# Hybrid decoder layer on eight cores: gates stored apart, rows turned two steps ahead, scores in two banks, last convolution tap on ScalarE

## Chip, cores, metric

One Trainium2 chip (trn2), all 8 cores, each running the same program on its own share of the data: core c takes batch c // 2 and, of that sequence, half of the query blocks of 256 tokens. There is no exchange between cores. The metric is the device time of the slowest core in microseconds (us), median over runs.

## What is computed

From the reference, one layer on x of (4, 4096, 1024):

```python
proj = jnp.einsum('btd,dc->btc', x, w_in)            # 3592 columns
q_dn, k_dn, v_dn, z_dn, b_dn, a_dn, q_mb, k_mb, v_mb = jnp.split(proj, ...)
qkv  = silu(causal_depthwise_conv(concat([q, k, v]), conv_w))   # 4 taps
y_dn = gated_deltanet(...)   # chunks of 64: (I + A)^-1, then a recurrence over the state
y_mb = moba_attention(...)   # own block of 256 plus the 3 best earlier ones, 4 heads of 128
h    = layer_norm(ALPHA * x + concat([y_dn, y_mb]) @ w_out)
gates = top-1 group, top-2 expert in it (16 experts, width 256)
x    = layer_norm(ALPHA * h + sum_e gates[:, e] * swiglu_e(h))
```

## The kernel before

Each core runs five programs one after the other, with a barrier of all its engines between them. In each, every engine (TensorE `pe`, ScalarE `act`, VectorE `dve`, GpSimd `pool`, SyncE `sp`) works through a list of its own, strictly in order; `wait_ge(signal, key)` holds its next instruction until another engine's instruction of that key is done. So a late operation holds all that stands behind it on its engine.

1. **Projection** (`build_proj`): 8 groups of 512 tokens, 26 units in each. A unit is 8 matmuls into one of 4 PSUM banks (`bank(s % PB)`), which `act` empties: `kd`, `vd`, `qd` (the DeltaNet inputs, to be convolved) into `RAW`, `km`, `qm` (attention, to be rotated) into `RB`. `dve` convolves `RAW` into `AC` with one `ts` (tap 0) and three `stt` (taps 1 to 3), `act` takes SiLU of `AC` two units later. `dve` also multiplies the rotated half (`TB`, written over `yT`), sums keys for the block means (`kmf`, `kmb`) and picks blocks (`gG`, `gSB`). `pool` copies the 3 columns of halo and adds the rotation.
2. **Scalars** (`build_scalars`): decays and norms, 20 us.
3. **Rounds** (`build_rounds`): 36 rounds over 32 tiles of 128 tokens, each round written out in `ROUND`. `a*` squares the chunk matrix A and builds the inverse Z up to A^8, `b*` finishes the inverse of the tile before (with A^16, and A^32 made by `b0` into `A32`) and joins the two chunks of a tile, `c*` is the recurrence, `n*` the norm, `dec` makes the next decay matrices (`argB`, `argG` by `pool`; `DB`, `EG`, `DG` by `act`). At each `t` stands a turn of attention: 288 units (`AUNITS`) over 9 turns a round. A unit v puts its scores into bank 6, `act` takes their exponential into `PT[v % 3]`, and unit v + 1's place on `pe` holds first the scores of v + 1, which wait for `pt` of v, and then the product of v with the values (bank 7). Bank 3 serves `A32`, `Td` and `Zoff`.
4. **Output** (`build_output`): 16 tiles. `pe` multiplies by w_out (`mix`), `dve` adds x (`res`) and takes moments, `act` normalizes one step later (`nrm`), `pool` applies scale and shift (`g`, `h`), `pe` transposes h three steps later, and router logits follow in the fourth. After each fourth tile `route(b)` on `dve` computes gates and places; gates go into columns 1024 to 1027 of the tile's row buffer `HR` (12 buffers of 1152 columns), and `sp` stores the whole row of 4608 B to `s_h`, nine steps after `mix` of the tile. `pool` scatters token numbers of 4 B to `s_id`, and when all have landed it gathers `idt`, from which come the list of rows (`ids`) and of weights (`wu`). The same queue of `sp` loads x (`xt`, 3 buffers) and the first experts' weights.
5. **Experts** (`build_experts`): 19 tiles of 128 rows, 4 experts each, 76 steps. `pool` gathers rows (`X`) and weights (`we`; a tile whose weights are already there skips them). `act` casts rows to `Xb`, `pe` turns them, `act` brings the turned rows to `xT`; then per step gate and up product (`gu`), `sg` on `act`, `he` on `dve`, a turn, `heT` on `act`, and the down product (`d`). Once a tile `act` also runs Ln, Exp and `nrm` of a finished tile, with a table load before and after.

Of the kernel before, what the change touches and what calls it, by code (L numbers as in the profile page):

```python
# [6 lines left out]
AF = mybir.ActivationFunctionType  # L7
# [6 lines left out]
D = 1024  # L14
T = 4096
TOWN = 2048
# [112 lines left out]
def declare_dram(nc, C):  # L129
# [29 lines left out]
    C.s_h = nc.dram_tensor('s_h', [TOWN, ROW], F32).ap()  # L159
# [134 lines left out]
def build_proj(nc, C, es, tab):  # L294
# [49 lines left out]
    with nc.Block() as block:  # L344
# [81 lines left out]
        def _(e):  # L426
            act = Eng(e)
            for s in range(N + L_SS + 1):
                if s < N:
# [4 lines left out]
                    if kind in CONV:  # L434
# [6 lines left out]
                        dst = R[:, 0:259] if kind == 'qd' else R[:, 3:515]  # L441
                        evac.inc(act.act(dst, bk[:, 0:n], AF.Copy), 'ev', u)
# [34 lines left out]
        def _(e):  # L477
# [11 lines left out]
            for s in range(N + L_SS + 1):  # L489
                if s < N and UNITS[s][1] in CONV:  # L490
# [9 lines left out]
                    if c >= 3:  # L500
                        dve.wait_ge(evac, 'silu', CONVS[c - 3])
                    dve.wait_ge(evac, 'ev', u)
                    vec.inc(dve.ts(A_[:, 0:n], R[:, 0:n], tap(0), ALU.mult), 'c0', u)
                    for k in range(1, 4):
                        dve.wait_ge(vec, 'c%d' % (k - 1), u)
                        vec.inc(dve.stt(A_[:, 0:n], R[:, k:k + n], tap(k), A_[:, 0:n], ALU.mult, ALU.add), 'conv' if k == 3 else 'c%d' % k, u)
# [246 lines left out]
def attention_units():  # L753
# [7 lines left out]
ROUND = ['a0', 't', 'b0', 'c0', 't', 'a1', 't', 'b1', 'fin', 'a2', 't', 'b2', 'c1', 't', 'a3', 't', 'b3', 'n1', 'dec', 'a4', 't', 'b4', 'n2',  # L761
         't', 'a5', 'b5', 'n3', 'c2', 't']
# [4 lines left out]
def round_items():  # L767
# [4 lines left out]
    for r in range(NROUND):  # L772
        for s in ROUND:
            if s == 't':
                turn += 1
                while u < min(NA, turn * NA // TURNS):
                    yield ('att', u)
                    if u > 0 and AUNITS[u - 1][2] == 2 * AUNITS[u - 1][0] + 1:
                        ready.append(u - 1)
                    u += 1  # L780
# [35 lines left out]
def build_rounds(nc, C, es, tab):  # L816
# [23 lines left out]
    A32 = sb('A32', [128, NH, 128], BF16)  # L840
# [19 lines left out]
    PT = many('PT', 3, [128, 512], BF16)  # L860
# [10 lines left out]
    with nc.Block() as block:  # L871
        @block.tensor
        def _(e):
# [21 lines left out]
            def inverse_step(t, k, bk):  # L895

                p = t % 2
                a = A32 if k == 5 else Al[p][k % 2]
# [8 lines left out]
            for i, (kind, v) in enumerate(ITEMS):  # L907
                if kind == 'att':
                    if v < NA:
# [12 lines left out]
                    if v > 0:  # L922
                        u = v - 1
                        j, h, n = AUNITS[u]
                        if n == 0 and u > 0:
                            pe.wait_ge(vec, 'ytk', u - 1)
                        pe.wait_ge(evac, 'pt', u)
                        for qt in range(2):
                            for kt in range(2):
                                ins = pe.mm(bank(7)[:, qt * 256:qt * 256 + 129], PT[u % 3][:, kt * 256 + qt * 128:kt * 256 + (qt + 1) * 128],  # L930
                                            C.vaug[:, 2 * n + kt, h, :], n == 0 and qt == 0 and kt == 0, n == 2 * j + 1 and qt == 1 and kt == 1,
                                            skip_group_check=True)
                        products.inc(ins, 'pv', u)
# [37 lines left out]
                elif kind == 'b0':  # L971
                    t, p = v, v % 2
                    pe.wait_ge(evac, 'A', t, 4)
                    pe.wait_ge(vec, 'B', t, 4)
                    if t > 0:
                        pe.wait_ge(vec, 'Zoff', t - 1)
                    for h in range(NH):
                        ins = pe.mm(b4(3)[:, h, :], Bl[p][0][:, h, :], Al[p][0][:, h, :], True, True)
                    products.inc(ins, 'A32', t)
# [3 lines left out]
                elif kind == 'b1':  # L983
                    pe.wait_ge(evac, 'A32', v)
                    inverse_step(v, 5, 4)
                elif kind == 'b2':
                    t = v
                    pe.wait_ge(vec, 'Yd', t)
                    for h in range(NH):
                        ins = pe.tr(bank_bf(3)[0:64, h * 128:(h + 1) * 128], Yd[t % 2][:, h, 0:64], C.ident_bf[:])  # L990
                    products.inc(ins, 'Td', t)
                elif kind == 'b3':
# [5 lines left out]
                elif kind == 'b4':  # L998
                    t = v
                    pe.wait_ge(evac, 'M1', t)  # L1000
                    for h in range(NH):
                        ins = pe.mm(bank(3)[:, h * 64:(h + 1) * 64], M1n[:, h, :], Yd[t % 2][:, h, 64:128], True, True)
                    products.inc(ins, 'Zoff', t)
                elif kind == 'b5':
# [52 lines left out]
        def _(e):  # L1057
            act = Eng(e)
            for i, (kind, v) in enumerate(ITEMS):
                t, p = (v, v % 2) if kind != 'fin' else (0, 0)  # L1060
                if kind == 'att' and v < NA:
                    if v >= 3:
                        act.wait_ge(products, 'pv', v - 3)
                    act.wait_ge(products, 'scores', v)
                    evac.inc(act.act(PT[v % 3][:], bank(6), AF.Exp, scale=SCALE), 'pt', v)
# [29 lines left out]
                elif kind == 'b0':  # L1095
                    act.wait_ge(products, 'A32', t)
                    if t >= 1:
                        act.wait_ge(products, 'Z', t - 1, 5)
                    evac.inc(act.act(A32[:], b4(3), AF.Copy), 'A32', t)
                elif kind == 'b2':  # L1100
# [5 lines left out]
                    evac.inc(act.act(Td[0:64], h4(bank_bf(3)[0:64, 0:512])[:, :, 0:64], AF.Copy), 'Td', t)  # L1106
                elif kind == 'b3':
# [6 lines left out]
                elif kind == 'b5':  # L1114
# [24 lines left out]
        def _(e):  # L1139
            dve = Eng(e)  # L1140
            for i, (kind, v) in enumerate(ITEMS):
                t, p = (v, v % 2) if kind != 'fin' else (0, 0)
                if kind == 'att':
                    u = v - 1
                    if u in AN:
# [48 lines left out]
                elif kind == 'b1':  # L1194
                    if t < 2:
# [758 lines left out]
```

## Time and profile before

| what | us |
|---|---|
| three runs | 1647.63, 1666.26, 1695.13; median 1666.26 |
| profiled execution, its own time | 1657.46 |
| its span, core 1, the slowest | 1655.9 |
| the other cores' spans | 1604.0 to 1649.9 |
| TensorE busy, core 1 | 1164.7 (70%) |
| VectorE busy | 960.2 (58%) |
| ScalarE busy | 802.7 (48%) |
| GpSimd busy | 722.2 (44%) |

The stages of core 1 by their first and last instructions: loads 0 to 37, projection to 463, scalars to 483, rounds to 1034, output (last instruction of its tail at 1294) to 1295, experts to the end. A wait is written as who waited, for whom, us in total, times, and the longest. "Idle before" an instruction is its engine's idle time just ahead of it, with what ended it. Since the stages are parted by barriers, what one of them gives back shortens the whole by as much on the same core.

### The profile page before, as it was taken

To read this page: it belongs to the slowest core of one execution; us is meant where nothing else is said; L and a number is where in the kernel's file an instruction comes from. 1 tells how busy PE (TensorE), PEld (TensorE's weight loads), DVE (VectorE), ACT (ScalarE), POOL (GpSimd) and SP (SyncE) were. 2 spreads that over 40 slices of the span, in tenths; PEclk is the share of its full clock that TensorE was granted. 3 is DMA by queue.
4 is the path that set the end of the run, shared out by engine and by line. 5 is a ranking of instruction groups with operands and counts; after the bars stand their busy time and mean duration, and the time that the engine had idled before them with its cause. 6 is when DMAs were issued, how large, how long until landed. Compare 5 with 4: busy or idle time off the path is not lost. (4 is left out here: it accounts for less than half of the span.)

```text
span 1655.9 us, 26240 instructions; the slowest of 8 cores (1604.0 to 1655.9 us)
## 1 busy us (share of the span) xinstructions
PE 1164.7 (70%) x9952; PEld 760.1 (46%) x9952; DVE 960.2 (58%) x1908; ACT 802.7 (48%) x1501; POOL 722.2 (44%) x825
## 2 busy tenths in 40 slices
PE   1878898898847777777777776676350486767684
PEld 0444444444436666676667665354250132323232
DVE  0788888888835666666676664474250243434344
ACT  0444444444447777777777775221110253536354
POOL 2445545445445545556565561356140232324241
PEclk9999999999869999999999999788655698989797
DMA  9954435552355654543446210777959115251510
GB/s 153 159 110 95 87 76 105 98 95 60 66 86 81 93 77 81 91 76 74 77 79 92 58 30 2 251 154 63 109 67 47 45 51 199 60 206 62 192 50 29
DMA packets 120350, 152.60 MB, mean 92 GB/s; under 512 B 59677, under 2 KB 93598, under 8 KB 118688
## 3 DMA queue, kind: packets, MB, share of 16 engines
q0 software_dynamic: 39616, 80.04, 25.1%
q1 hardware_dynamic: 80608, 70.89, 23.8%
q8 instruction: 79, 1.29, 0.3%
q14 instruction: 47, 0.39, 0.1%
HBM read 265.98 MB, written 59.42 MB: 197 GB/s over the span
## 5 line engine op out<-in xcount | busy, mean ns | idle before, releaser
L86 PE MATMUL ps<-yT,W 128*128 128x512 bf16 (+2 forms) x1280 | 250.3, 350 | 41.0 <-DMA W<-w_mix 41.0
L103 DVE SCALAR_TENSOR_TENSOR AC<-RAW,cw,AC 128x512 f32<-128x512 f32 (+1 forms) x288 | 252.6, 877 | 10.2
L86 PE MATMUL ps<-qT,kT 128*128 128x256 bf16 x576 | 149.6, 285 | 104.8 <-ACT PT L92 103.2
L86 PE MATMUL ps<-we,xT 128*128 128x512 bf16 x608 | 164.4, 420 | 83.3 <-DMA we<-s_we,wu 48.2
L92 ACT ACTIVATE PT<-ps 128x512 bf16<-128x512 f32 x288 | 171.1, 594 | 54.5 <-PE ps L86 52.2
L86 PEld LDWEIGHTS ps<-yT,W 128*128 128x128 bf16 x1280 | 121.1, 100 | 129.8 <-DMA W<-w_mix 36.7
L1880 POOL DMA_INDIRECT we<-s_we,wu x76 | 78.1, 1027 | 209.9 <-PE ps L86 185.9
L106 DVE CAST B<-ps 128x512 bf16<-128x512 f32 x128 | 88.1, 688 | 122.7 <-PE ps L86 122.5
L86 PEld LDWEIGHTS ps<-we,xT 128*128 128x128 bf16 x608 | 59.0, 105 | 175.8 <-DMA we<-s_we,wu 47.6
L103 DVE SCALAR_TENSOR_TENSOR he<-sg,X,ps 128x256 bf16<-128x256 f32 x76 | 35.8, 471 | 178.4 <-ACT sg L92 178.4
L86 PE MATMUL ps<-biasT,ident_bf 128*128 128x256 bf16 x512 | 132.0, 283 | 0.0
L92 ACT ACTIVATE A<-ps 128x512 bf16<-128x512 f32 (+1 forms) x192 | 114.2, 595 | 15.0 <-PE ps L86 12.0
L86 PE MATMUL ps<-vaug,PT 128*128 128x129 bf16 x1152 | 117.1, 226 | 2.5 <-DVE ytk L95 1.9
L86 PEld LDWEIGHTS ps<-qT,kT 128*128 128x128 bf16 x576 | 58.0, 101 | 128.1 <-ACT PT L92 122.9
L92 ACT ACTIVATE OUT<-AC 128x512 bf16<-128x512 f32 (+1 forms) x96 | 53.5, 558 | 117.3 <-DVE AC L103 117.2
L92 ACT ACTIVATE sg<-ps 128x256 f32<-128x256 f32 x76 | 29.2, 384 | 163.8 <-PE ps L86 163.6
L86 PE MATMUL ps<-W,yT 128*128 128x512 bf16 (+1 forms) x640 | 106.1, 312 | 0.0
L86 PEld LDWEIGHTS ps<-vaug,PT 128*128 128x128 bf16 x1152 | 92.2, 101 | 12.9 <-DVE ytk L95 4.1
L95 POOL TENSOR_TENSOR Z<-ic,Bd 64x256 bf16<-64x256 bf16 x64 | 50.3, 785 | 102.9 <-PE ps L86 55.1
L99 DVE TENSOR_SCALAR AC<-RAW,cw 128x512 f32<-128x512 f32 (+1 forms) x96 | 45.7, 477 | 82.3 <-ACT RAW L92 56.3
L92 ACT ACTIVATE RAW<-ps 128x512 f32<-128x512 f32 (+1 forms) x96 | 50.3, 524 | 81.0 <-PE ps L86 80.9
L92 ACT ACT_TABLE_LOAD x42 | 53.9, 1283 | 69.0 <-PEq L1712 61.1
(275 smaller groups left out, 2769.2 us busy)
## 6 DMA issues: line engine op xcount, KB each, us to landing
s_we<-w_e POOLq DMA_DIRECT2D x48, 512.0 KB, 6.6
s_h<-HR SPq DMA_DIRECT2D x16, 576.0 KB, 29.3
yT<-xT POOLq DMA_DIRECT2D x8, 1024.0 KB, 14.6
Pbc<-s_P SPq DMA_DIRECT2D x32, 256.0 KB, 5.6
xt<-x_own SPq DMA_DIRECT2D x16, 512.0 KB, 6.7
we<-s_we SPq DMA_DIRECT2D x12, 512.0 KB, 6.9
W<-w_mix POOLq DMA_DIRECT2D x4, 1280.0 KB, 51.2
s_k<-OUT SPq DMA_DIRECT2D x32, 128.0 KB, 2.4
```

Of the source, the lines that this page charges most:

```text
L86: return self.put(self.e.matmul(out, lhsT=lhsT, rhs=rhs, start=start, stop=stop, **k))
L92: return self.put(self.e.activation(out=out, in_=in_, func=func, **k))
L95: return self.put(self.e.tensor_tensor(out=out, in0=in0, in1=in1, op=op))
L99: return self.put(self.e.tensor_scalar(out=out, in0=in0, scalar1=s1, scalar2=None, op0=op0))
L103: return self.put(self.e.scalar_tensor_tensor(out=out, in0=in0, scalar=scalar, in1=in1, op0=op0, op1=op1))
L106: return self.put(self.e.tensor_copy(out=out, in_=in_))
L1880: ld_w[x].inc(e.indirect_dma_start(out=C.we[:, x, :], out_offset=None, in_=C.s_we, in_offset=bass.IndirectOffsetOnAxis(ap=C.wu[:, i, x:x + ...
```

## The change

- **Convolution**: `act` copies the unit out of PSUM as before, and ahead of that copy multiplies the same PSUM columns by tap 3 into `AC`. `dve` drops its `ts`; its three `stt` now add taps 0 to 2.
- **Rounds**: `A32` and its copy are gone. `b1` multiplies Z by A^16 into `T1` (copied by `dve`), `b2` multiplies by A^16 once more; so the b steps are seven. All of them use bank 4, and bank 3 becomes a second bank of scores. On `pe` an attention turn now first takes the product with the values of unit v - 2, then the scores of v, which wait for `pt` of v - 2. `PT` has 4 buffers. The b steps have other places in `ROUND`; the turns are still 9.
- **Output**: rows are 1024 columns (4096 B), in 5 buffers. `sp` stores tile q's row three steps after `mix` of it, as soon as `h` is there and ahead of the load of `xt` for step q + 3. Gates go to a tensor `GR`, by one `tt` for a batch of four tiles, and to `s_g` in rows of 16 columns (64 B), one store for a batch, issued right behind the store of row 4b + 5.
- **Experts**: a second gather brings each tile's gates (`XG`). The turn of tile i's rows and its copy to `xT` stand two steps earlier (k = 4i - 2), the cast `Xb` two steps earlier still than it was.

```diff
@@ build_proj, scalar
+                        m = 256 if kind == 'qd' else 512
+                        act.wait_ge(ld_k['cw'], 0)
+                        if c >= 3:
+                            act.wait_ge(evac, 'silu', CONVS[c - 3])
+                        act.act(AC[c % 3][:, 0:m], bk[:, n - m:n], AF.Identity, scale=cw[:, i, TAPCOL[kind], 3:4])
                         evac.inc(act.act(dst, bk[:, 0:n], AF.Copy), 'ev', u)
@@ build_proj, vector
-                    vec.inc(dve.ts(A_[:, 0:n], R[:, 0:n], tap(0), ALU.mult), 'c0', u)
-                    for k in range(1, 4):
+                    for k in range(3):
...
@@ rounds
-ROUND = ['a0', 't', 'b0', 'c0', 't', 'a1', 't', 'b1', 'fin', 'a2', 't', 'b2', 'c1', 't', 'a3', 't', 'b3', 'n1', 'dec', 'a4', 't', 'b4', 'n2',
-         't', 'a5', 'b5', 'n3', 'c2', 't']
+ROUND = ['a0', 't', 'b0', 'c0', 't', 'a1', 'b1', 't', 'fin', 'b2', 'a2', 't', 'b3', 'c1', 't', 'a3', 'b4', 't', 'n1', 'dec', 'b5', 'a4', 't', 'n2',
+         't', 'a5', 'b6', 'n3', 'c2', 't']
...
+                    for u in ([v - 2] if 2 <= v < NA else [NA - 2, NA - 1] if v == NA else []):
...
+                        products.inc(ins, 'pv', u)
                     if v < NA:
...
-                        if v > 0:
-                            pe.wait_ge(evac, 'pt', v - 1)
+                        if v > 1:
+                            pe.wait_ge(evac, 'pt', v - 2)
                         for kt in range(2):
-                            out = bank(6)[:, kt * 256:(kt + 1) * 256]
+                            out = bank(3 + 3 * (v % 2))[:, kt * 256:(kt + 1) * 256]
...
                 elif kind == 'b1':
+                    pe.wait_ge(vec, 'Z', t, 4)
+                    for h in range(NH):
+                        ins = pe.mm(bank(4)[:, h * 64:(h + 1) * 64], Al[p][0][:, h, :], Z[p][0][:, h, :], True, True)
+                    products.inc(ins, 'T1', t)
...
-                elif kind == 'b0':
-                    act.wait_ge(products, 'A32', t)
-                    evac.inc(act.act(A32[:], b4(3), AF.Copy), 'A32', t)
...
+                    vec.inc(dve.copy(T1[:], h4(bank(4)[:, 0:256])), 'T1', t)
@@ output, vector and sync
-                for j in range(4):
-                    H = HR[(4 * b + j) % NHR]
-                    vec.inc(dve.ts(H[:, D:D + 4], GT[:, j, :], s4['den'][:, j:j + 1], ALU.mult), 'row', b, j)
+                vec.inc(dve.tt(GR[:, 4 * b:4 * b + 4, 0:4], GT[:], w4(s4['den'][:]), ALU.mult), 'gates', b)
...
-            for t in range(1, N + 10):
-                q = t - 10
-                if q >= 0:
+            for t in range(1, N + 5):
+                q = t - 3
+                if 0 <= q < N:
                     sp.wait_ge(pol, 'h', q)
-                    sp.wait_ge(vec, 'row', q // 4, q % 4)
                     st_h[q % NHR].inc(sp.dma(C.s_h[q * 128:(q + 1) * 128, :], HR[q % NHR][:]), q)
+                if q % 4 == 1 and q > 4:
+                    b = q // 4 - 1
+                    sp.wait_ge(vec, 'gates', b)
+                    st_g.inc(sp.dma(C.s_g[b * 512:(b + 1) * 512, :].rearrange("(t p) g -> p t g", p=128), GR[:, 4 * b:4 * b + 4, :]), b)
                 if t >= N:
                     continue
@@ experts
+    TURN = {max(0, 4 * i - 2): i for i in range(NTILE)}
...
-            for s in range(-3, N + 6):
-                if (s + 3) % 4 == 0 and 0 <= (s + 3) // 4 < NTILE:
-                    i = (s + 3) // 4
+            for s in range(-5, N + 6):
+                if (s + 5) % 4 == 0 and 0 <= (s + 5) // 4 < NTILE:
+                    i = (s + 5) // 4
                     act.wait_ge(ld_x[i % NX], i)
...
-                if 0 <= k < N and S[k][1] == 0:
-                    i = S[k][0]
+                if k in TURN:
+                    i = TURN[k]
...
+                ld_g[i % NX].inc(e.indirect_dma_start(out=XG[i % NX][:], out_offset=None, in_=C.s_g,
```

## Rows read from the trace of the kernel before

**Rows 1.** The cores: span and mean granted TensorE clock.

```profile
core 1: 1655.9 us, clock 0.881
core 7: 1604.0 us, clock 0.890
```

**Rows 2.** Stages of core 1: length, busy us (instructions), clock, DMA share, GB/s.

```profile
37.00:463.00 426.00, 360.69 (x2256) 187.77 (x2254) 362.33 (x609) 182.62 (x377) 201.19 (x301) 0.93 0.52 95
483.00:1030.00 547.00, 423.13 (x5800) 374.73 (x5797) 345.64 (x726) 405.05 (x747) 294.54 (x328) 0.95 0.43 72
1295.00:1656.00 361.00, 249.93 (x1216) 110.21 (x1216) 139.69 (x234) 167.76 (x285) 116.39 (x114) 0.87 0.31 102
```

**Rows 3.** Waits of TensorE in the projection, 37 to 463 us.

```profile
PE ps L86 <- DVE yT L95: 27.1, 10, 3.3
PE ps L86 <- DVE kmb L99: 19.4, 8, 2.5
```

**Rows 4.** Groups of the projection, from the page (busy, mean ns, idle before).

```profile
L99 DVE TENSOR_SCALAR AC<-RAW,cw 128x512 f32<-128x512 f32 (+1 forms) x96 | 45.7, 477 | 82.3 <-ACT RAW L92 56.3
L92 ACT ACTIVATE RAW<-ps 128x512 f32<-128x512 f32 (+1 forms) x96 | 50.3, 524 | 81.0 <-PE ps L86 80.9
```

**Rows 5.** Waits in the rounds, 483 to 1030 us.

```profile
PE ps L86 <- ACT PT L92: 103.6, 109, 4.2
ACT PT L92 <- PE ps L86: 52.2, 136, 1.1
```

**Rows 6.** Groups in the rounds, by shape.

```profile
L92 ACT ACTIVATE A<-ps 128x512 bf16<-128x512 f32 x160 | 95.3, 596 | 13.4 <-PE ps L86 12.0
L95 DVE TENSOR_TENSOR Z<-ps,Z 128x256 bf16<-128x256 f32 x128 | 52.9, 413 | 1.1 <-PE ps L86 1.1
```

**Rows 7.** Timeline in one round: ScalarE, then TensorE.

```profile
702.79 0.63 ACT L92 ACTIVATE DG<-argG 128x512 f32<-128x512 f32 x1 [0.57 <-POOL argG L1275]
...
704.59 0.40 PE L86 MATMUL ps<-qT,kT 128*128 128x256 bf16 x1 [3.44 <-ACT PT L92]
```

**Rows 8.** DMA issues in the output stage: count, KB each, median us to landing.

```profile
s_h<-HR SPq DMA_DIRECT2D x16, 576.0 KB, 29.3
xt<-x_own SPq DMA_DIRECT2D x16, 512.0 KB, 6.7
s_id<-moe,posu POOLq DMA_INDIRECT x16, 36.8
```

**Rows 9.** Timeline of the output stage's end, GpSimd and VectorE.

```profile
1229.57 0.24 DVE L95 TENSOR_TENSOR rL<-ps,rb 128x80 f32<-128x80 f32 x1 [6.81 <-PE ps L86]
...
1291.01 1.20 POOL L1673 DMA_INDIRECT idt<-s_id,rowu  x1 [48.57 <-issue]
```

**Rows 10.** Groups in the output tiles, 1052 to 1222 us; then two steps of SyncE.

```profile
L95 POOL TENSOR_TENSOR HR<-HR,g 128x1024 f32<-128x1024 f32 x16 | 37.7, 2354 | 98.9 <-ACT HR L92 98.9
...
L103 DVE SCALAR_TENSOR_TENSOR HR<-xt,ps 128x512 f32<-128x512 f32 x32 | 21.7, 686 | 77.3 <-DMA xt<-x_own 43.1 <-PE ps L86 17.7 <-DMA moe<-c_moe 16.4
...
L92 ACT ACTIVATE HR<-HR,sm 128x1024 f32<-128x1024 f32 x16 | 19.7, 1234 | 8.1 <-DVE sm L103 7.9
...
1072.20 0.33 SPq L113 DMA_DIRECT2D xt<-x_own  x1
...
1078.72 0.33 SPq L113 DMA_DIRECT2D xt<-x_own  x1
```

**Rows 11.** Waits of VectorE and TensorE: output tiles 1052 to 1222 us, experts from 1295 us.

```profile
DVE HR L103 <- DMA xt<-x_own: 43.1, 3, 27.9
...
PE ps L86 <- ACT xT L92: 35.1, 16, 2.8
```

**Rows 12.** Timeline of the first expert tile.

```profile
1303.68 1.00 POOL L1873 DMA_INDIRECT X<-s_h,ids  x1 [0.27 <-issue]
1306.12 6.30 PE L86 MATMUL ps<-we,xT 128*128 128x512 bf16 x16 [1.12 <-ACT xT L92]
...
1313.00 1.06 ACT L92 ACTIVATE Xb<-X 128x1024 bf16<-128x1024 f32 x1
```

More of the change, by code:

```diff
@@ L908, in _ @@
                 if kind == 'att':
+                    for u in ([v - 2] if 2 <= v < NA else [NA - 2, NA - 1] if v == NA else []):
+                        j, h, n = AUNITS[u]
+                        if n == 0 and u > 0:
+                            pe.wait_ge(vec, 'ytk', u - 1)
+                        pe.wait_ge(evac, 'pt', u)
+                        for qt in range(2):
+                            for kt in range(2):
+                                ins = pe.mm(bank(7)[:, qt * 256:qt * 256 + 129], PT[u % 4][:, kt * 256 + qt * 128:kt * 256 + (qt + 1) * 128],
+                                            C.vaug[:, 2 * n + kt, h, :], n == 0 and qt == 0 and kt == 0, n == 2 * j + 1 and qt == 1 and kt == 1,
+                                            skip_group_check=True)
+                        products.inc(ins, 'pv', u)
                     if v < NA:
@@ L921, in _ @@
                         products.inc(ins, 'scores', v)
[L922 to L933, printed above, removed]
                 elif kind == 'a0':
@@ L983, in _ @@
                 elif kind == 'b1':
-                    pe.wait_ge(evac, 'A32', v)
-                    inverse_step(v, 5, 4)
-                elif kind == 'b2':
+                    t, p = v, v % 2
+                    pe.wait_ge(vec, 'Z', t, 4)
+                    for h in range(NH):
+                        ins = pe.mm(bank(4)[:, h * 64:(h + 1) * 64], Al[p][0][:, h, :], Z[p][0][:, h, :], True, True)
+                    products.inc(ins, 'T1', t)
+                elif kind == 'b2':
+                    t, p = v, v % 2
+                    pe.wait_ge(vec, 'T1', t)
+                    for h in range(NH):
+                        ins = pe.mm(bank(4)[:, h * 64:(h + 1) * 64], Al[p][0][:, h, :], T1[:, h, :], True, True)
+                    products.inc(ins, 'Z', t, 5)
+                elif kind == 'b3':
                     t = v
@@ L1001, in _ @@
                     for h in range(NH):
-                        ins = pe.mm(bank(3)[:, h * 64:(h + 1) * 64], M1n[:, h, :], Yd[t % 2][:, h, 64:128], True, True)
+                        ins = pe.mm(bank(4)[:, h * 64:(h + 1) * 64], M1n[:, h, :], Yd[t % 2][:, h, 64:128], True, True)
                     products.inc(ins, 'Zoff', t)
-                elif kind == 'b5':
+                elif kind == 'b6':
                     t, p = v, v % 2
@@ L1143, in _ @@
                 if kind == 'att':
-                    u = v - 1
-                    if u in AN:
+                    for u in ([v - 2] if v < NA else [NA - 2, NA - 1]):
+                        if u not in AN:
+                            continue
                         a = AN[u]
@@ L1194, in _ @@
                 elif kind == 'b1':
+                    dve.wait_ge(products, 'T1', t)
+                    vec.inc(dve.copy(T1[:], h4(bank(4)[:, 0:256])), 'T1', t)
+                elif kind == 'b2':
                     if t < 2:
@@ L1203, in _ @@
                     vec.inc(ins, 'Yd', t)
-                elif kind == 'b4':
+                elif kind == 'b5':
                     dve.wait_ge(products, 'Zoff', t)
-                    vec.inc(dve.copy(Yd[p][0:64, :, 64:128], h4(bank(3)[0:64, 0:256])), 'Zoff', t)
+                    vec.inc(dve.copy(Yd[p][0:64, :, 64:128], h4(bank(4)[0:64, 0:256])), 'Zoff', t)
                 elif kind == 'c0':
@@ L1346 @@
 NTILE = 19
-ROW = 1152
+GCOLS = 16
 NX = 6
@@ L1565, in _ @@
             vec.inc(dve.memset(idt[:], FAR), 'idt0')
[L1566 to L1568 removed]
+            vec.inc(dve.memset(GR[:], 0.0), 'gr0')
+            dve.wait_ge(vec, 'gr0')
             dve.wait_ge(ld['moe'], 0)
@@ L1733, in build_experts @@
     ld_w = [sig('e_w%d' % i, 16) for i in range(4)]
+    ld_g = [sig('e_g%d' % i, 16) for i in range(NX)]
     st_o = [sig('e_o%d' % i, 16) for i in range(NX)]
```

73 lines of the change are left out of this document (35 added, 38 removed).

## Prediction

> **What bounds the kernel now.** I read the cores first, then the stages, then in each stage who waited for whom, and the timeline where a wait was long.
>
> The cores differ by 3% at nearly one clock [rows 1]. They do the same work, so the difference is in waits, and the slowest core sets the time. The profiled execution took 1657.46 us, its span 1655.9 us, so 1.6 us lie around the span; it is 8.8 us below the median of the three runs. The sum below is made against the span.
>
> In the projection TensorE and VectorE are busy 361 and 362 of 426 us, about 85% each, ScalarE 183 [rows 2]. TensorE's long waits there are for VectorE, which comes late with the rotated half and with the block means, 46.5 us together [rows 3]. VectorE is the engine to relieve, ScalarE the one with room.
>
> In the rounds TensorE is busy 423 and ScalarE 405 of 547 us [rows 2], and each waits for the other: TensorE 103.6 us for `PT`, ScalarE 52.2 us for scores [rows 5]. The timeline shows the dear kind of wait: ScalarE works through `DB`, `EG` and `DG` in order, the exponential stands behind them, and TensorE, which may not start the next scores before it, idles 3.44 us; its first matmul then runs at 0.40 us, at the lower of its two clocks [rows 7]. So one bank of scores ties two engines in lock-step, and the bound is this tie, not an engine.
>
> In the output stage no engine is the bound. Stores of rows take 29.3 us to land and scatters 36.8 [rows 8]. After the last scatters GpSimd waits 48.6 us before it may gather `idt` [rows 9]; all other engines are done by then. VectorE loses 43.1 us to late loads of x [rows 11]. By the code the stores come in bunches: a row is complete only after `route`, so four become free at once, and the last four only when the router is done.
>
> In the experts TensorE waits 35.1 us, in 16 of 19 tiles, for `xT`, which stands on ScalarE behind Ln, Exp, `nrm` and two table loads [rows 11].
>
> **The projection.** Removed from VectorE: 96 `ts`, 45.7 us [rows 4]. Added to ScalarE: 96 multiplications out of PSUM in the shapes of the copy to `RAW`, so 50.3 us more [rows 4], to some 233 of 426. The first `stt` begins later by that multiplication (0.52 us) and earlier by the `ts` it no longer follows (0.48 us): even. What is gained is not 45.7 us of VectorE but what TensorE no longer waits for: at most the 46.5 us of [rows 3]; at least nothing, if the copy of each unit, now 0.52 us later, holds banks and `RB` as long. VectorE's load falls from 362 to 316 us, which is well under TensorE's 361, and three more banks stand ahead of a late copy, so I take three quarters of the upper end, rounded up: -36 us.
>
> **The rounds.** ScalarE loses 32 copies of `A32`, 596 ns each [rows 6]: -19 us. VectorE gains 32 copies of 128x256 out of PSUM, at most 413 ns each as the sum of that shape takes [rows 6]: +13 us, beside 201 us in which it is idle, so nothing on the path. On TensorE products of 64 columns replace products of 128: a gain of a few tenths of a us a round. Scores now wait for `pt` two units back. Long waits come with `EG` and `DG`, that is with 16 of the 32 tiles: 16 x 3.44 = 55 us at most. The other 93 share 48.6 us, 0.52 each, less than the one exponential by which the second bank sets them ahead, and go. The long ones don't go whole: while ScalarE is in `dec`, TensorE runs one unit further and stops at the next thing it needs, the copy of A for `a5`, which stands behind `dec` too; I take half. New waits: `b5` stands one turn behind `b4`, with a copy (M1n) between; some 0.4 us in each of 32 rounds, 13 us. So TensorE's 103.6 us shrink to half of the long ones (27) plus 13 plus what ScalarE then holds back. ScalarE has 405 - 19 = 386 us of work and keeps its other waits (547 - 405 - 52 = 90 us), which makes 476; TensorE has 423 + 40 = 463 plus its other waits, 20. With both so near each other neither is met exactly: 492, -55 us. Bounds: -104 if all of [rows 5] went, and -10 if only part of the copies does.
>
> **The output stage.** Its tail first. Rows leave three steps after `mix`, so when the last scatters are issued no row is left to store: the 48.6 us fall to one landing, 6.7 us if it is that of x [rows 8]. The 43.1 us of late loads go for the same reason. Together 85 us. Against it stands a new wait. On `sp` the load of x for tile t now stands behind `h` of tile t - 3, and behind it the load of weights. `nrm` of tile t comes on VectorE behind the sums of tile t + 1, so there is a ring over two tiles: load 6.7 us [rows 8], two sums of 0.69 us and two moments taken as long, with the small ones 3; `nrm` 1.2; two passes on GpSimd of 2.35; issues 0.7 [rows 10]: 16.3 us for two tiles, 8.2 a tile, where SyncE's steps were 6.5 us [rows 10]. Over 13 tiles that is 22 us. For tiles 8 and 12 the load also stands behind the gates of `route`: one landing each, 13 us together. 85 - 35 = 50 us. The small operations of the end (from 1229.6 us on [rows 9]) stay. Bounds: -85 without the new waits, and 0 if stores land as late as now. The nearest row for a single store is the load of x, 512 KB in rows of the new size, at 6.7 us; so I take -50 us.
>
> The gates' store is 512 pieces of 64 B a batch, which nothing before has; the nearest row is the scatter, 128 pieces of 4 B, 36.8 us when it stands among row stores [rows 8]. Only the last one is awaited, beside the last scatters, so it costs between nothing and 37 us; with the queue empty I take nothing. The Trainium skill (DMA: Bandwidth & Descriptors, Specifications) says that below 512 B the DMA engines read, modify and write; by that rule the gates are a cost that the wide rows did not have, and each store of them would delay the rows around it. How it would end is the second rival below.
>
> **The experts.** `xT` two steps ahead removes the 35.1 us [rows 11]. `Xb` now stands one step behind the issue of its gather, where it stood three behind, and in front of `sg` and `heT`; a wait of 1 to 2 us in ScalarE for a tile, beside TensorE's work now that `gu` is ready: I put 0.3 us a tile on the path, 6 us. At the start `Xb` of tile 1 stands in front of `xT` of tile 0. The gather of tile 1 is issued at 1303.68 and its rows were there by 1313.0, when `Xb` began without a wait; the first `gu` began at 1306.12 [rows 12]. So it may slip by up to 9 us; half, since later weights then wait for nothing: 5. The second gather costs GpSimd 19 issues of 1.0 us, in a stage where it is busy 116 of 361 us [rows 2]. -35 + 11 = -24 us; bounds -35 and +5.
>
> **Sum.** 36 + 55 + 50 + 24 = 165 us off 1655.9, and 1.6 around it: 1492; I say 1490.
>
> **Rivals.**
> 1. *The stores stay slow.* If it isn't the bunches that make them slow but the amount (8.4 MB a core remain of 9.4), the tail and the loads keep most of their waits: the output stage gives 10 us, not 50. 1530. For it: the scatters are late too, on another queue, so more than one queue's order is at work. Against: in the projection 95 GB/s went on beside the work, with stores in it, and TensorE's waits there are for VectorE [rows 2, 3].
> 2. *Small pieces or stuck stores hold the loads of x* (slower). In the new order each load of x stands right behind a row store on the same queue, and tile t + 3 starts with it. One load took 27.9 us [rows 11]. If that were the rule for the 13 loads that stand behind a store, 13 x (27.9 - 6.7) = 276 us more; with the other stages' 115 off: 1819. It decides from about 115 + 50 = 165 us, 13 us a load. The same skill page (Back-pressure in remote DMA) says that stalled writes stall the engine's other queues; the trace agrees in that scatters on GpSimd's queue land as late as rows on SyncE's [rows 8].
> 3. *ScalarE becomes the bound.* 50 us more in the projection in front of every evacuation, and the rounds held at its own order: projection -10, rounds -25. 1546.
> 4. *1 and 3 together*: 10 + 25 + 10 + 24 = 69 us, 1588; and if the experts' late start eats their gain and the waits of the rounds only move, 1635 or more, no change.
> 5. *Better*: loads of x land in 3 us and the rounds give 80: 1440.
>
> **How the numbers follow.** My forecast 0.50, rival 1 0.20, rival 3 0.13, rival 4 0.06 in its first form and 0.03 as no change, rival 5 0.05, rival 2 0.03. 2% is about what a measurement of this kernel can tell from no change; from the median that is below 1633 or above 1700. Faster 0.94, same 0.03, slower 0.03. The forecast's own range is 1455 to 1525; with rivals 1 and 3 the range for 8 in 10 is 1445 to 1560.
>
> **What would show it.** In the profile after: in the projection VectorE's `ts` gone, ScalarE near 233 us, TensorE's waits for yT and kmb under 15 us together. In the rounds a stage of about 492 us and under 40 us of waits for `PT`, some waits for A or M1n in their place. In the output stage rows landing in under 10 us, `idt` gathered within 10 us of the last scatter, steps of 8 us and waits for x at tiles 8 and 12; cores within 1% of each other. In the experts no wait for `xT`, a late first `gu`, ScalarE waiting for X before `Xb`. The prediction is wrong if stores still land in 20 us or more, or if ScalarE's waits in the rounds stay above 150 us.

## The result and the profile after

| | before | after | both (experiment) | scatter64 (experiment) |
|---|---|---|---|---|
| median us | 1673.34 (4 runs) | 1600.65 (4 runs) | 1508.40 (4 runs) | 1511.46 (1 run) |
| lowest to highest | 1647.63 to 1695.13 | 1588.82 to 1609.65 | 1507.41 to 1529.02 | |
| ratio to before, 95% | | 0.9644 (0.9574 to 0.9715) | 0.9039 (0.8994 to 0.9084) | |

In some executions the cores of one die show a lower granted clock and the time is some per cent longer: medians and ranges include them, ratios and differences leave them out.

The change saves 3.6%, some 60 us, where 165 were forecast. The time is outside the range. It lies between the two forms of rival 4, but by chance: that rival has ScalarE as the bound in projection and rounds, which gave 25 and 47 us and not its 10 and 25. By the same count the kernel before took 1656.95, 1659.62 and 1668.53 us in the three sets of runs of this document, so a difference of some 10 us between kernels of different sets is not read here.

First the cores and the stages of core 1, the slowest, after the change (length, then busy us of each engine with its instructions, clock, DMA share, GB/s).

```profile
core 1: 1606.4 us, clock 0.880
...
core 4: 1565.5 us, clock 0.892
```

```profile
37.00:438.00 401.00, 352.21 (x2256) 185.59 (x2256) 317.30 (x513) 233.30 (x474) 210.76 (x301) 0.95 0.54 101
...
458.00:962.00 504.00, 401.40 (x5802) 349.40 (x5800) 360.16 (x764) 378.13 (x717) 294.27 (x328) 0.97 0.42 78
962.00:1253.00 291.00, 131.90 (x650) 86.06 (x650) 99.12 (x285) 37.23 (x73) 92.79 (x51) 0.64 0.58 95
1253.00:1606.00 353.00, 246.79 (x1216) 107.60 (x1216) 140.36 (x240) 169.63 (x285) 135.73 (x133) 0.87 0.32 102
```

The lines answer to [rows 2]. The projection took 401 us where it took 426, the rounds 504 for 551, the experts 353 for 361. (The stretch of the rounds in [rows 2], 483 to 1030, ends four us before the stage does; the output stage of before begins at 1034.45. TensorE is busy 423.7 us in the 551.) Only the output stage grew: 291 us, with TensorE busy 132. Its length can be read more sharply as the time from the issue of the first load of `wout` to the first gather of `X`, on each core:

| output stage, us | lowest core | median | highest core |
|---|---|---|---|
| before | 218.3 | 231.8 | 265.8 |
| after | 280.9 | 287.3 | 293.0 |

The forecast was 50 us less; it became 55 us more at the median and 30 more on core 1 (262.8 to 293.0). This step decides the case, so its traces come next. Groups and DMA issues of the page after the change, which answer to [rows 8] and to `HR<-xt` in [rows 10], with VectorE's wait for x, which answers to [rows 11]:

```profile
L103 DVE SCALAR_TENSOR_TENSOR HR<-xt,ps 128x512 f32<-128x512 f32 x32 | 20.6, 682 | 139.9 <-DMA xt<-x_own 116.2
...
xt<-x_own SPq DMA_DIRECT2D x16, 512.0 KB, 7.5
s_h<-HR SPq DMA_DIRECT2D x16, 512.0 KB, 9.8
...
DVE HR L103 <- DMA xt<-x_own: 116.2, 11, 45.3
```

The median row store lands in 9.8 us where it took 29.3, as the change meant. Yet VectorE waits 116.2 us for x where it waited 43.1 (111.6 to 128.9 over the eight cores, for 26.2 to 46.4). The timeline shows what stands there. GpSimd's queue, the last batch of scatters and what follows:

```profile
1219.04 0.97 POOL L1669 DMA_INDIRECT s_id<-moe,posu  x1 [13.70 <-DVE cc L109]
...
1222.75 0.97 POOL L1669 DMA_INDIRECT s_id<-moe,posu  x1 [0.27 <-issue]
1249.19 1.20 POOL L1677 DMA_INDIRECT idt<-s_id,rowu  x1 [25.47 <-issue]
1255.38 1.05 POOL L1889 DMA_INDIRECT X<-s_h,ids  x1 [5.00 <-DVE X L109]
```

The wait before `idt` fell from 48.57 [rows 9] to 25.47 us, not to one landing. Over the cores it fell less: in the kernel before only cores 0 and 1 wait that long, the other six 23.9 to 28.0 us; after the change all eight wait 21.4 to 25.6. The same wait of before on its core 0 and core 7:

```profile
1290.65 1.20 POOL L1673 DMA_INDIRECT idt<-s_id,rowu  x1 [52.83 <-issue]
...
1241.75 1.20 POOL L1673 DMA_INDIRECT idt<-s_id,rowu  x1 [23.89 <-issue]
```

And in slices of 10 us around the first batch, whose four scatters go out from 1055.5 us on (columns as above):

```profile
1042.00:1052.00 10.00, 9.10 (x60) 6.07 (x58) 5.36 (x11) 2.11 (x4) 1.43 (x1) 0.96 0.82 260
1052.00:1062.00 10.00, 10.00 (x58) 6.50 (x58) 1.51 (x4) 2.11 (x4) 8.93 (x7) 0.83 0.56 60
1062.00:1072.00 10.00, 2.54 (x12) 0.97 (x10) 0.00 (x0) 0.00 (x0) 3.08 (x2) 0.73 0.96 25
1072.00:1082.00 10.00, 0.00 (x0) 0.00 (x0) 0.00 (x0) 0.00 (x0) 0.00 (x0) 0.50 0.93 22
1082.00:1092.00 10.00, 0.00 (x0) 0.00 (x0) 0.00 (x0) 0.00 (x0) 0.00 (x0) 0.50 0.89 21
1092.00:1102.00 10.00, 0.00 (x0) 0.00 (x0) 3.12 (x7) 0.36 (x2) 0.00 (x0) 0.50 0.74 185
```

Ahead of the scatters the DMA engines move 260 GB/s at a busy share of 0.82. Behind them they are as busy (0.96, 0.93, 0.89) and move 25, 22 and 21 GB/s. For 20 us no engine of the core works at all. After the second batch there is such a stretch again, shorter (1162 to 1172 us, 0.99 at 41 GB/s). After the last one, with no load or store left, the engines of the core and the DMA engines are idle together. This is what the prediction had not read: it saw late stores and late scatters together and took the bunches of stores for the cause.

### The profile page after: what moved, and what is told of

Read it like the earlier page. It is cut to its first block and busy times, and to the rows that moved or that the text cites. A ratio compares the mean times of both kernels' runs of the same rounds, so it can differ in the third digit from the quotient of the medians.

```text
span 1606.4 us, 26289 instructions; the slowest of 8 cores (1565.5 to 1606.4 us)
## 1 busy us (share of the span) xinstructions
PE 1137.8 (71%) x9952; PEld 732.5 (46%) x9952; DVE 923.9 (58%) x1827; ACT 826.2 (51%) x1565; POOL 751.1 (47%) x844
## 5 line engine op out<-in xcount | busy, mean ns | idle before, releaser
L86 PE MATMUL ps<-we,xT 128*128 128x512 bf16 x608 | 159.3, 410 | 70.8 <-DMA we<-s_we,wu 59.5
L1898 POOL DMA_INDIRECT we<-s_we,wu x76 | 78.2, 1030 | 173.1 <-PE ps L86 123.6
L86 PE MATMUL ps<-qT,kT 128*128 128x256 bf16 x576 | 144.6, 277 | 0.0
L103 DVE SCALAR_TENSOR_TENSOR he<-sg,XG,ps 128x256 bf16<-128x256 f32 x76 | 36.4, 478 | 165.5 <-ACT sg L92 151.5
L95 POOL TENSOR_TENSOR HR<-HR,g 128x1024 f32<-128x1024 f32 x16 | 37.6, 2351 | 150.6 <-ACT HR L92 150.6
L103 DVE SCALAR_TENSOR_TENSOR HR<-xt,ps 128x512 f32<-128x512 f32 x32 | 20.6, 682 | 139.9 <-DMA xt<-x_own 116.2
L92 ACT ACTIVATE A<-ps 128x512 bf16<-128x512 f32 (+1 forms) x160 | 94.8, 592 | 5.5 <-PE ps L86 4.1
L92 ACT ACT_TABLE_LOAD x42 | 53.9, 1283 | 84.6 <-PE ps L86 40.6
L92 ACT ACTIVATE sm<-mv,eps 128x1 f32<-128x1 f32 x16 | 4.7, 294 | 170.6 <-DVE sm L103 138.2
L92 ACT ACTIVATE AC<-ps,cw 128x512 f32<-128x512 f32 (+1 forms) x96 | 59.0, 615 | 56.5 <-PE ps L86 56.3
L86 PEld LDWEIGHTS ps<-vaug,PT 128*128 128x128 bf16 x1152 | 77.3, 99 | 16.1 <-ACT A L92 4.5
L86 PE MATMUL ps<-we,heT 128*128 128x512 bf16 x304 | 83.8, 402 | 0.0
```

What stands on the lines that cost most here:

```text
L86: return self.put(self.e.matmul(out, lhsT=lhsT, rhs=rhs, start=start, stop=stop, **k))
L92: return self.put(self.e.activation(out=out, in_=in_, func=func, **k))
L95: return self.put(self.e.tensor_tensor(out=out, in0=in0, in1=in1, op=op))
L103: return self.put(self.e.scalar_tensor_tensor(out=out, in0=in0, scalar=scalar, in1=in1, op0=op0, op1=op1))
L1898: ld_w[x].inc(e.indirect_dma_start(out=C.we[:, x, :], out_offset=None, in_=C.s_we, in_offset=bass.IndirectOffsetOnAxis(ap=C.wu[:, i, x:x + ...
```

## The experiments

Theory S: the scatters of token numbers, 128 pieces of 4 B each, hold the DMA engines and with them loads and stores. Theory G: the new gates' store of 64-B pieces does it (512 pieces a batch). Theory L: the new order on SyncE's queue does it, each load of x behind a row store.

**late_scatter**: the 16 scatters behind the last tile.

```diff
-                t = step - 5
-                if 0 <= t < N and t % 4 == 3:
-                    b = t // 4
-                    ... 4 scatters, posu[b % 2]
+            for b in range(4):
+                ... 4 scatters, posu[b]
             pool.wait_ge(sc_i[0], 2, 3)
```

> The changed kernel, with all 16 scatters of token numbers (4-byte pieces) issued by GpSimd after its last tile instead of after each batch of four tiles; four buffers of places instead of two. Row stores, gates and loads stand where the change put them. Theory S (the scatters among row stores stall the memory; in the changed kernel each of the three long stretches without work begins within 10 us of the first scatters of a batch): the stretches go, VectorE's wait for x in the output stage falls from 116 us to under 25, the stage from 291 us to about 200, the whole to about 1515. Theory G (the 64-byte pieces of the gates' stores do it) and theory L (each load of x stands behind h and a row store, and that alone costs it): no change in the wait or the stage, 1600, within 10.

Measured: 1535.22 us (1533.40 to 1543.48), ratio to before 0.9211 (0.9110 to 0.9312), 65 us under the kernel after. The output stage is 220.6 us at the median of the cores for 287.3. The long stretches without work among the tiles are gone, and the row store lands in 2.9 us. S had asked for more: 1515 us, a stage of 200 and under 25 us of waits for x. VectorE still waits 43.5 us, in ten pieces of at most 8.0 (43.5 to 50.1 over the cores), so part of what S was charged with is something else:

```profile
DVE HR L103 <- DMA xt<-x_own: 43.5, 10, 8.0
```

The last scatters now stand with nearly nothing beside them, and still GpSimd waits before `idt`. From the timeline of its slowest core, with two slices of that wait:

```profile
1162.72 0.97 POOL L1665 DMA_INDIRECT s_id<-moe,posu  x1 [0.30 <-issue]
1194.98 1.20 POOL L1673 DMA_INDIRECT idt<-s_id,rowu  x1 [31.29 <-issue]
...
1172.00:1182.00 10.00, 0.00 (x0) 0.00 (x0) 0.00 (x0) 0.00 (x0) 0.00 (x0) 0.50 0.00 0
1182.00:1192.00 10.00, 0.00 (x0) 0.00 (x0) 0.00 (x0) 0.00 (x0) 0.00 (x0) 0.50 0.00 0
```

So a scatter is slow by itself, not only among stores: 31.3 us here, 17.6 to 31.3 over the cores. The trace shows the DMA engines idle in that time. What it shows as busy behind the scatters of the kernel after are thus the loads and stores that stand beside them, not the scatters.

**gates_late**: the four gates' stores behind the last row.

```diff
-                if q % 4 == 1 and q > 4:
-                    b = q // 4 - 1
-                    sp.wait_ge(vec, 'gates', b)
-                    st_g.inc(sp.dma(C.s_g[...], GR[:, 4 * b:4 * b + 4, :]), b)
+            for b in range(4):    # behind the loop
+                sp.wait_ge(vec, 'gates', b)
+                st_g.inc(sp.dma(C.s_g[...], GR[:, 4 * b:4 * b + 4, :]), b)
```

> The changed kernel, with the four stores of gates (64-byte pieces) all issued at the end of the stage instead of one per batch; so no load of x stands behind the router either. Theory G: the long stretches go, the output stage falls to about 200 us. Theory S: they stay, each behind a batch of scatters; the stage gives back at most the two landings behind the router, 10 to 15 us of 291.

Measured in one run: 1572.94 us, 28 under the median after; output stage 271.4 us. The stretches without work stay, behind the scatters, and VectorE still waits 96.2 us for x, so G does not explain them:

```profile
DVE HR L103 <- DMA xt<-x_own: 96.2, 8, 28.2
```

That loads no longer stand behind `route` can account for part of the 28; one run does not settle how much.

**loads_first**: load of x first, row stores five tiles behind instead of three.

```diff
-NHR = 5
+NHR = 8
 ...
-            for t in range(1, N + 5):
-                q = t - 3
-                ... store of row q, gates, then load of x for t
+            for t in range(1, N + 7):
+                ... load of x for t
+                q = t - 5
+                ... store of row q, gates
```

> The changed kernel, with SyncE's list in another order: the load of x for tile t first (after the sums of t - 3), the row store of tile t - 5 behind it instead of t - 3 ahead of it, 8 row buffers instead of 5. Scatters and gates as in the change. Theory L: no load of x is late any more, steps fall from 8 to 10 us to about 6.5 outside the router, the output stage from 291 us to about 200. Theory S: steps before the first scatters fall to about 6.5 us, 20 us in all, and the long stretches stay: 270.

Measured: 1539.80 us (1524.40 to 1550.81). The difference to the kernel after is 73 us, from the runs of 1524.40 and 1530.44, and the stage agrees: 216.9 us for 287.3. That is near what L expected (200) and far from what S did (270). Packets still take long after each batch of scatters (the row store lands in 15.1 us), but the loads have been issued before. The order of the queue decides how much of a stretch of slow DMA reaches the engines. Since late_scatter gives nearly as much with the order kept, neither S nor L is the whole cause: most of the loss needs both.

**old_tail**: projection and rounds of the kernel after, output stage and experts of the kernel before (`ROW = 1152`, `NHR = 12`, gates in the row, stores ten tiles behind). The edit in words:

```diff
-    build_output, build_experts of the kernel after
+    build_output, build_experts of the kernel before
```

> The changed projection and rounds with the output and expert stages of before (rows with gates in them, 12 buffers, rows turned in their own step): that part of the change undone. By the stages of the two traces the changed output stage takes 30 us more and the experts 7 us less, so this kernel takes 20 to 25 us less than the changed one, some 1578, and 70 less than before. If the output stage of before only looked shorter because its core came to it later, it is no faster than the changed kernel: 1600.

Measured: 1588.51 us (1582.74 to 1602.19), ratio 0.9536 (0.9406 to 0.9666). Projection and rounds alone are worth 4.6% by the ratio, 71 to 77 us; the new output stage and experts together gave nothing of the forecast 74 us. By the medians they took 12, where 20 to 25 were expected, but the ratio of the kernel after, 0.9644, lies inside this interval, so that they cost time is not shown.

The output stage is 260.5 us here at the median of the cores, and was 231.8 with the same code in the kernel before. Some 20 of the 29 us stand in the wait before `idt` (27.2 to 47.3 at the medians), and a pattern goes with it, each core's time counted from its own first instruction. Neighbours (0 and 1, 2 and 3, and so on) whose last scatters go out close together wait long. In old_tail pairs 0/1, 2/3 and 6/7 are 6 to 7 us apart and wait 36.1 to 54.5 us; pair 4/5 is 24 apart and waits 21.3 and 24.5. In the kernel before pair 0/1 is 5 us apart and waits 52.8 and 48.6; the others are 20 or more apart and wait 23.9 to 28.0. That one core's scatters slow its neighbour's fits this, but no run shifts one against the other, and before_late has a pair that breaks it (2 and 3, 2 us apart: 46.6 and 21.0), so it is not shown.

**both**: the edits of late_scatter and loads_first together.

> The kernel after with both edits that were tried alone: the 16 scatters of token numbers behind the last tile (1535 alone, 65 off 1601), and on SyncE's queue the load of x ahead of the row stores, which stand behind tile t - 5 with 8 buffers (1540 alone, 61 off). If both edits take away the same loss, the wait for late loads after a scatter, they don't add: 1515 to 1530, the output stage near 200 us. If they take away two losses (the scatters one, the order of the queue with its ring of loads another), 1475 to 1495 and an output stage of 165 to 175 us.

Measured: 1508.40 us (1507.41 to 1529.02), ratio 0.9039 (0.8994 to 0.9084), 6% under the kernel after (0.9039 / 0.9644 = 0.937). It lies below what was expected of one loss (1515 to 1530) and above what was expected of two (1475 to 1495): the losses overlap in part. The stage is 195.4 us at the median, 25 below late_scatter. On no core has VectorE a wait for x left, and on the slowest `idt` waits 31 us for the scatters alone (15.6 to 31.1 over the cores):

```profile
1169.98 1.20 POOL L1673 DMA_INDIRECT idt<-s_id,rowu  x1 [31.12 <-issue]
1176.14 1.05 POOL L1884 DMA_INDIRECT X<-s_h,ids  x1 [4.96 <-DVE X L109]
```

**before_late**: the kernel before with its 16 scatters behind the last tile.

```diff
-                        (4 scatters in the step of each fourth tile, posu[b % 2])
+            (16 scatters behind the last tile, posu[b])
```

> The kernel before the change with the 16 scatters behind the last tile and nothing else. Theory: the scatters among row stores are what makes stores and loads slow there too, so that the median falls from 1677 by 40 us or more, the long wait before idt included (stores still come late by the code, four at once, but land in under 15 us). Rival: before's bunches of four row stores are slow by themselves, and with 16 scatters behind them the tail only grows: 1670 to 1700.

Measured: 1631.23 us (1615.66 to 1665.63), ratio 0.9719 (0.9658 to 0.9780), 2.8% or some 45 us less, as S expected (40 or more); the rival wanted 1670 to 1700. The row store lands in 9.8 us instead of 29.3 [rows 8], with the stores in the same bunches of four and 576 KB each. One core's median says little here (7.8 to 31.6 us over the cores of the kernel before); over the eight it is now 7.0 to 10.5. Clearer still, VectorE's waits for x, 26.2 to 46.4 us in the kernel before, are gone: six cores have none, the longest is 0.4 us, on core 0. What stays is the wait before `idt`, 21.0 to 47.7 us. Row stores of the slowest core, x on core 0, `idt` on the slowest:

```profile
s_h<-HR SPq DMA_DIRECT2D x16, 576.0 KB, 9.8
...
DVE HR L103 <- DMA xt<-x_own: 0.4, 1, 0.4
...
1248.38 1.20 POOL L1669 DMA_INDIRECT idt<-s_id,rowu  x1 [38.22 <-issue]
```

So stores and loads among the tiles of before were late for the scatters, not for the bunches.

**scatter64**: the scatters stay where they are, among the stores, but each token number is written 16 times, as one piece of 64 B into a place of its own.

```diff
-    C.s_id = nc.dram_tensor('s_id', [4 * TOWN, 1], F32).ap()
+    C.s_id = nc.dram_tensor('s_id', [4 * TOWN, 16], F32).ap()
 ...
-                            in_=K[:, M_TID + 4 * b + j:M_TID + 4 * b + j + 1], in_offset=None, ...
+                            in_=TI[:, 4 * b + j, :], in_offset=None, ...    # TI: the numbers, 16 copies each
 ...
-            products.inc(pe.tr(bank(7)[:, 32:32 + NTILE], idt[0:NTILE, :], ...), 'ids')
+            products.inc(pe.tr(bank(7)[:, 32:32 + NTILE], idt[0:NTILE, :].rearrange("r (i o) -> r i o", o=16)[:, :, 0], ...), 'ids')
```

> The kernel after with each token number scattered as a piece of 64 B (16 copies of it) into its own 64 B instead of 4 B, at the same places in the order. If it is the small piece, 16 of which share 64 B of memory, that makes a scatter dear, the long stretches without work after each batch go and the time is near 1540. If the number of pieces, or the indirect write as such, does it, they stay at 25 to 40 us each and the time is 1590 to 1610.

Measured in one run: 1511.46 us, 89 below the kernel after with no change of order, lower than the 1540 expected. Page, timeline and the same slices as above (its scatters begin at 1052.1 us, on core 3, its slowest):

```profile
xt<-x_own SPq DMA_DIRECT2D x16, 512.0 KB, 4.7
s_h<-HR SPq DMA_DIRECT2D x16, 512.0 KB, 3.4
```

```profile
1154.79 1.20 POOL L1680 DMA_INDIRECT idt<-s_id,rowu  x1 [2.19 <-issue]
1167.10 1.05 POOL L1892 DMA_INDIRECT X<-s_h,ids  x1 [11.11 <-DVE X L109]
```

```profile
1042.00:1052.00 10.00, 7.77 (x48) 4.68 (x47) 6.98 (x14) 4.22 (x8) 4.72 (x2) 1.00 0.46 188
1052.00:1062.00 10.00, 7.44 (x47) 4.63 (x45) 4.78 (x7) 0.69 (x3) 8.72 (x6) 1.00 0.49 161
1062.00:1072.00 10.00, 4.52 (x24) 4.17 (x24) 4.71 (x15) 3.31 (x6) 4.78 (x3) 0.61 0.62 211
1072.00:1082.00 10.00, 3.85 (x13) 1.51 (x14) 8.81 (x29) 0.64 (x3) 4.60 (x2) 0.54 0.00 0
1082.00:1092.00 10.00, 8.13 (x52) 5.13 (x50) 4.40 (x9) 2.11 (x4) 0.61 (x1) 1.00 0.87 266
```

Behind the scatters the DMA engines go on at 161 and 211 GB/s, and at 1072 they are idle: nothing is stuck. The wait before `idt` is 2.2 us in place of 25.5, the same on all eight cores; the gather of 16 times as many bytes and the pass behind it cost 6 us more (11.11 for 5.00). The stage is 208.2 to 211.8 us on all eight cores. VectorE still waits 55.8 us for x, in 12 pieces of at most 7.1: the order of SyncE's queue, which this kernel keeps. The number of scatters, of pieces and their place are as in the kernel after. What makes a scatter dear is thus that its pieces are of 4 B or that 16 of them share 64 B of memory. Which of the two was not tried: pieces of 4 B, each in 64 B of its own, would have told it. Nor was a kernel with these scatters and the loads first.

**both_exp**: both, and in the experts the gather of rows earlier, of gates later.

```diff
             gather(0)
+            gates(0)
+            weights(0, 0)
+            gather(1)
-            for x in range(4):
+            for x in range(1, 4):
                 weights(0, x)
-            gather(1)
+            gates(1)
             for s in range(N + 8):
-                if s % 4 == 2 and s // 4 + 2 < NTILE:
+                if s % 4 == 0 and s // 4 + 2 < NTILE:
                     gather(s // 4 + 2)
+                if s % 4 == 3 and s // 4 + 2 < NTILE:
+                    gates(s // 4 + 2)
```

> The kernel before this one in the list, with the experts' issues changed: the gather of rows for tile 1 stands behind the first weights instead of behind all four, the later gathers of rows two steps earlier, and each gather of gates three steps behind its rows. Theory: the experts gave 7 us instead of 24 because ScalarE waits for X (43.5 us, 13 times, longest 6.9) in front of sg and heT, and because the second gather stands in front of weights on GpSimd. Then the stage falls by 10 to 20 us against both, ScalarE's waits for X before Xb fall below 10 us and the first gu begins 5 us sooner. Rival: the stage hangs on the gather of weights (TensorE waits 59.5 us for them), whichever order rows and gates have: within 4 us of both.

Measured: 1511.64 us (1507.94 to 1520.85), no gain over both (1508.40). The theory falls. Its own signs came true in part: ScalarE's waits for X are 8.6 us for 49.8, and the first `gu` begins 10.9 us after the first gather of `X` for 14.4. But TensorE's waits for weights grew, from 51.5 to 59.4 us over the cores to 64.4 to 72.4. Those of the slowest core in the experts, both first, then both_exp (us, times, longest):

```profile
PE ps L86 <- DMA we<-s_we,wu: 54.2, 39, 6.9
```

```profile
PE ps L86 <- DMA we<-s_we,wu: 72.4, 42, 6.6
```

From the first gather of `X` to the core's end it is 334.0 us at the median in both and 343.8 here, but this execution, 1520.85 us, was the longest of its kernel. What ScalarE no longer waits for, TensorE waits for instead. That rows moved ahead of the gathers of weights push them back fits this, but was not tried by itself.

## Why the prediction was wrong

The misses add up on core 1, against the profiled executions (1657.46 and 1608.28): projection 11, rounds 8 with the scalars left even, experts 16, output 80. That makes 115 us, and the forecast of 1490 missed 1608 by 118; 2 of the rest are its rounding from 1492.

**The step that failed** is the first of the output stage: "when the last scatters are issued no row is left to store: the 48.6 us fall to one landing", and with it "the 43.1 us of late loads go for the same reason". Both rest on the reading that stores come in bunches and make everything late. before_late shows otherwise: bunches kept, scatters moved, stores land in 9.8 us and the waits for x are gone. late_scatter shows that scatters need 17.6 to 31.3 us with no row beside them. So the tail of core 1 gave 23.1 us (48.57 to 25.47), not 42, and even that is not shown to come from the stores. At the median of the cores the tail went from 27.2 to 24.0 us only: the 48.6 us of [rows 9] were those of two cores of eight. The late loads, 43.1 us, did not go but became 116.2.

Neither sign that the prediction named against itself came: stores landed in 9.8 us, and ScalarE was idle 126 of 504 us in the rounds. Neither looked at the loads. Of the signs for it, two were missed plainly besides: `idt` within 10 us of the last scatter (26.4), and cores within 1% of each other (2.6%).

**The ring of loads behind `h`** (22 us, and 13 for the gates) was right as a mechanism. With the scatters out of the way, taking the loads out of that order gives 25 us of stage (220.6 to 195.4); 35 were forecast. But the ring did more than it was charged for: loads issued late meet the slow stretch. That is how loads_first alone can give 70 us of stage (287.3 to 216.9) with every scatter in place, and why the stage grew by 55 us at the median. Rows 8 held the hint: a scatter of 0.5 KB landed in 36.8 us, later than a store of 576 KB. I wrote that for rival 1 and as the price of the gates' pieces, and did not ask what the scatter does to its neighbours.

**Rival 2** had the right place (loads held on a queue) with the wrong culprit. The gates' pieces of 64 B are not it, as gates_late shows. Its other half, that stuck transfers stall the rest, is what the slices show. Its price was 276 us; VectorE's waits for x grew by 73. **Rival 1** was right that the bunches were not the cause and that tail and loads keep their waits; its own cause, the amount of data, was wrong, since the same 8.4 MB land in 2.9 us a row once the scatters are gone (late_scatter).

**The projection**: the engines were as forecast, ScalarE 233.3 us busy (forecast 233) and VectorE 317.3 (316). The gain was 25 us instead of 36. The 36 were all to come from waits; TensorE's idle time gave 16.5 of the 25 (65.3 to 48.8 us), and 8.5 are its own busy time (360.7 to 352.2 us, at a granted clock of 0.95 for 0.93), which stood in no term. Waits of TensorE after, 37 to 438 us, which answer to [rows 3]:

```profile
PE ps L86 <- DVE kmb L99: 18.5, 8, 2.4
PE ps L86 <- DVE yT L95: 16.8, 15, 2.4
```

35.3 us of 46.5 are left where under 15 were expected. `kmb`, 8 times, is unmoved (19.4 to 18.5): that it hangs on the chain of one unit and not on VectorE's load fits, but was not tried. The multiplication out of PSUM is also dearer than the copy whose time I took: 59.0 us in all for 50.3. Both in the kernel after, in their larger shape:

```profile
L92 ACT ACTIVATE AC<-ps,cw 128x512 f32<-128x512 f32 x64 | 43.9, 686 | 56.3 <-PE ps L86 56.3
L92 ACT ACTIVATE RAW<-ps 128x512 f32<-128x512 f32 x64 | 37.7, 590 | 0.0
```

**The rounds**: 551 to 504 us, 47 for the forecast 55, and the near hit is partly luck. The forecast was made of waits, and the idle time of TensorE gave 25 us (127.3 to 102.6). Another 22 are its busy time (423.7 to 401.4 us, at a granted clock of 0.97 for 0.95), which the prediction put at a few tenths of a us a round and left out of the sum. Waits of TensorE, 458 to 962 us:

```profile
PE ps L86 <- ACT A L92: 36.2, 28, 2.6
PE ps L86 <- ACT M1n L92: 24.6, 32, 1.5
PE ps L86 <- DVE Z L95: 15.0, 29, 1.6
...
PE ps L86 <- ACT PT L92: 1.1, 2, 0.6
```

The 103.6 us for `PT` [rows 5] went altogether. What ScalarE's long stretches hold back is the copy of A, as forecast (36.2 us for 27 forecast as the half that stays). `M1n` waits in all 32 rounds, but 0.77 us each and not 0.4: 24.6 us for 13. These two terms are 21 us above forecast, and waits for `Z` of 15.0 us stood in no term. ScalarE's busy time, 378 us, is 8 below the forecast. old_tail bears out projection and rounds as a whole: 71 to 77 us measured, 91 forecast.

**The experts**: core 1 gained 8 us, and the forecast of 24 was made from its rows. Over the cores the stage fell from 357.7 to 335.6 us at the median, 22 us. The waits for `xT` fell from 35.1 [rows 11] to 7.8 us, one at the start. In their place the waits for weights grew on every core, from 38.5 to 48.2 us before to 53.9 to 60.2, a term that the sum did not have. both_exp bears it out from the other side: rows that come earlier gain nothing. What core 1 lost beyond the others is not settled.

## What to carry to other kernels

Compare the DMA engines' busy share with their GB/s in short slices: a share of 0.9 at 20 GB/s says that transfers are held, and what holds them is sought in what was issued just before. It need not show as busy itself. When a small transfer lands later than large ones beside it, cost what it does to them before crediting their order. Here a padded scatter (64 B a token instead of 4) took off 89 us, as much as both reorderings together (1511.46 and 1508.40 us). And look at a wait on all cores before it becomes a term: the 48.6 us of the slowest were not those of six others.

## What the runs showed of the hardware

While scatters of 128 pieces of 4 B, side by side in memory, had not landed, the loads and stores of the core crept: 21 to 25 GB/s at a busy share of 0.89 to 0.96 for 30 us behind the first batch of four in the kernel after. With little beside them 16 of them took 17.6 to 31.3 us after the last issue, and on the slowest core the DMA engines showed as idle meanwhile (late_scatter, the slices from 1172 us). The same number of pieces of 64 B, in 64 B of their own, took 2.2 us and held nothing (scatter64). The gates' stores, 512 pieces of 64 B, landed in 1.9 us in scatter64. The Trainium skill (DMA: Bandwidth & Descriptors, Specifications) says that below 512 B the DMA engines read, modify and write. Pieces of 4 and of 64 B are both below that line, and in these runs only those of 4 B were dear; the measurement decides.

ScalarE's multiplication of 128x512 out of PSUM by a value for each partition took longer than its plain copy in the same shape, 686 for 590 ns in the mean of 64.
